# A hybrid decoder layer in fp32 on eight cores: the recurrence's weights move to ScalarE's queue, with places of their own

## The chip, the cores and the metric

The kernel runs on one Trainium2 chip, on all 8 cores at once, with no traffic between the cores. The metric is the time of one execution on the device in microseconds, that of the slowest core. Each core has TensorE (matmul, PE), VectorE (DVE), ScalarE (ACT), GpSimd (POOL) and SyncE (SP), and 16 DMA engines that bring weights from HBM into SBUF. Transfers are issued by an engine's queue: here nearly all of them by SyncE, 13 by GpSimd.

## The reference

One layer with a residual stream x of 512 positions by 2048, all in fp32:

```python
proj = x @ w_in
q, k, v, g_attn, x_rnn, g_rnn, m_attn, m_rnn = split(proj)
y_attn = (sliding_window_attention(q, k, v) * silu(g_attn)) @ w_attn_out
h = rg_lru(causal_depthwise_conv(x_rnn, conv_w, conv_b), w_r, b_r, w_i, b_i, lru_lambda)
y_rnn = (h * silu(g_rnn)) @ w_rnn_out
mixed = sigmoid(m_attn) * y_attn + sigmoid(m_rnn) * y_rnn
x = layer_norm(alpha * x + mixed @ w_out)
```

rg_lru is a gated linear recurrence h[t] = a[t] * h[t-1] + u[t] over the positions, per channel, with a and u from two sigmoid gates of 16 block-diagonal 128x128 matmuls. Attention has 16 heads of 64, 4 key heads and a window of 128.

## The kernel before

Every core makes the output of its own 64 positions. For attention it needs these and the 128 before them; for the recurrence it needs x_rnn at every earlier position, so each core computes x_rnn for a shifted sequence of 512 positions (the unknown ones are zero), and all other projections for its 64 alone.

The channels of the recurrence come in 16 tiles of 128 (t, c in the program). The weights of one tile are two "wx" units of 512 KB, wx(t, 0) and wx(t, 1), each for half of the 2048 inputs. fp32 precision comes from a split: ScalarE makes the high part of a unit (`wx_high`), VectorE the rest (`wx_low`), and TensorE three matmuls per 128x128 block in `recurrence_part` (L964 to L966), 24 per half. All other weights are "own" units of 512 KB (128 rows by 1024 columns), 208 of them: q, ga, gr, ma, mr (projections of the 64 positions), at and rn (the two branches' output weights), and out. TensorE takes such a unit straight from where it landed, with four matmuls (`own_unit`, L1018). "kv" units are keys and values.

The order is written out by hand. STEPS holds A 0 to 7 (the first two tiles over x), K 0 to 7 (keys and values), then (c, 0) to (c, 3) for c from 2 to 15, then the tail T 0 to 7. (c, 0) and (c, 2) are the two halves of tile c's recurrence matmuls; (c, 1) and (c, 3) are batches of five or six own units each. The convolution, gates, decay and scan of tile c - 1 run on ScalarE and VectorE meanwhile. HELD are units of rn that are kept for the end: they give TensorE work while the last tile goes through ScalarE and VectorE. TAIL 1 is the batch that covers most of it; in TAIL 2 a unit of rn waits for the last tile of h_own.

Every transfer stands in STREAM, the order in which SyncE issues them. Each gets one of RING = 18 places of 512 KB (`raw`), or near the end one of 16 further places over xt (`raw_more`), which come free one by one as the last tile's matmuls have read xt (`prefix_used`). SLOT is the place of each item and BEFORE_IT the item that had it; the loop over STREAM assigns the place that is planned to be free first. On SyncE, `slot_free` waits until that former item is used up (an own unit by TensorE, a wx unit by VectorE's split), and everything behind it in the order waits too. After wx(a, 1) SyncE also waits for gate_lo_ready, a - 1, and issues the 128 KB of gate weights of tile a (L409).

Of the kernel before, what the change touches and what calls it, by code (L numbers as in the profile page):

```python
# [7 lines left out]
ALU = mybir.AluOpType  # L8
# [43 lines left out]
BEFORE += [(("rn", p), k) for p in range(2) for k in range(HK - 2 * p)]  # L52
HELD = [(("rn", p), k) for p in range(2) for k in range(HK - 2 * p, KT - 2)]
# [102 lines left out]
free = [(-1, i, None) for i in range(RING)]  # L156
free += [(DONE["rec", KT - 1, k // HK] - (HK - 1 - k % HK) / HK, RING + k, ("prefix", k, 0)) for k in range(KT)]
for item in STREAM:
    free.sort(key=lambda f: f[:2])
    _, slot, before = free.pop(0)  # L160
    SLOT.append(slot)
    BEFORE_IT.append(before)
    free.append((free_after(item), slot, item))
# [10 lines left out]
def hybrid_layer(nc, first_units, x_units, kv_units, wx_units, own_units, gate_units, lasting, passing, one_hot,  # L174
                 ln, out):
    with ExitStack() as ctx:
# [43 lines left out]
        g_rnn = sb("g_rnn", [P, 2, CHUNK])  # L220
        attn_t = sb("attn_t", [P, AT_K, OWN])
# [32 lines left out]
        sig_mr = sb("sig_mr", [P, 2, CHUNK])  # L254
# [15 lines left out]
        raw_landed = [sem(f"raw_landed{i}") for i in range(RING + KT)]  # L270
# [44 lines left out]
        def raw_of(item):  # L315
            slot = SLOT[AT[item]]
            return raw[:, slot, :] if slot < RING else raw_more[:, slot - RING, :]
# [44 lines left out]
        def _(sp_eng):  # L362
            def slot_free(s):

                before = BEFORE_IT[s]
                if before is None:
                    return
                kind, a, b = before
                if kind == "x":
                    sp_eng.wait_ge(x_lo_ready, x_number(UK * a + 1))  # L370
                elif kind == "first":
                    sp_eng.wait_ge(wx_lo_ready, 2 * a + 2)
                elif kind == "wx":
                    sp_eng.wait_ge(wx_lo_ready, wx_number(a, b))
                elif kind == "kv":
                    sp_eng.wait_ge(items_done, DONE["keys", a, 0])
                elif kind == "prefix":
                    if a % HK < HK - 1:
                        sp_eng.wait_ge(prefix_used, a - a // HK + 1)
                    else:  # L380
                        sp_eng.wait_ge(items_done, DONE["rec", KT - 1, a // HK])
                else:
                    sp_eng.wait_ge(items_done, DONE[before])

            for s, item in enumerate(STREAM):
# [16 lines left out]
                slot_free(s)  # L402
                sp_eng.dma_start(raw_of(item), src).then_inc(landed_sem(item), 16)  # L403
# [33 lines left out]
        def _(act):  # L437
# [33 lines left out]

            def convolution_begin(t):
                act.wait_ge(items_done, DONE["first", XU - 1, 0] if t < 2 else DONE["rec", t, 1])
                if t == 0:
                    act.wait_ge(lasting_landed, 16)
                if t >= 2:
                    act.wait_ge(gated_x, t)
                A(xc_of(t)[:, :], xr_bank[:, t % 2, :], ACT.Identity, scale=chan_sb[:, t, 3:4], bias=chan_sb[:, t, 4:5]  # L478
                  ).then_inc(conv_begun, 1)
# [41 lines left out]
            def group_sigmoid(g):  # L521
# [5 lines left out]
                elif kind == "mr":  # L527
                    act.wait_ge(attn_saved, 2)
                    A(sig_mr[:, p, :], own_bank[:, bank, :], ACT.Sigmoid).then_inc(bank_read[bank], 1)
# [11 lines left out]
            for step in STEPS:  # L541
# [17 lines left out]
                elif c == "K":  # L559
# [8 lines left out]
                    if j == 6:  # L568
                        wx_high(2, 0)
                elif j == 0 and c != "T":  # L570
# [4 lines left out]
                    wx_high(c, 1)  # L575
                    if c == 2:
# [12 lines left out]
                elif j == 2 and c != "T":  # L589
                    if c + 1 < KT:  # L590
                        wx_high(c + 1, 0)
                    if c == ATT:
# [24 lines left out]
        def _(dve):  # L617
# [184 lines left out]
            def merge(p):  # L802
                dve.wait_ge(items_done, DONE["own", ("rn", p), KT - 1])
                dve.wait_ge(*read_of(("mr", p)))
                V.tensor_tensor(mixed[:, p, :], misc[:, p, :], sig_mr[:, p, :], ALU.mult).then_inc(yr_ready, 1)
# [481 lines left out]
```

## Time and profile before

| | |
|---|---|
| time, median of 3 runs | 444.55 us (443.87 to 444.83) |
| the profiled execution | 443.41 us |
| span of its slowest core (core 1) | 441.6 us |
| spans of the other cores | 439.4 to 441.0 us (core 6 439.8, core 7 441.0) |
| TensorE busy | 426.5 us (97%) |
| VectorE, ScalarE busy | 206.9 us, 202.2 us |
| moved by the DMA engines, core 1 | 139.59 MB, mean 316 GB/s |
| granted TensorE clock, core 1 | 0.993 |

The span is the time from a core's first to its last instruction. The page gives busy time by engine and in forty slices of about 11 us; the other views are cut from the same trace: busy time in chosen stretches, the chain of work that ended last followed back from the end, who waited for whom, and the issues of transfers with their time to landing. PE is TensorE's matmuls, PEld its weight loads, SPq SyncE's sequencer. Times are in us from the start of the core's span.

### The profile page before, as it was taken

How to read it: one execution, taken by the hardware profiler on the slowest of the kernel's cores; microseconds unless marked ns; L12 is line 12 of the kernel's file. 1: busy time of each engine (PE TensorE's matmuls, PEld its weight loads, DVE VectorE, ACT ScalarE, POOL GpSimd, SP SyncE). 2: the span in 40 equal slices, each digit the busy share in tenths (PEclk: the TensorE clock that was granted, in tenths of full speed). 3: DMA queues.
4: the chain of work that ended last, by engine and by line, in shares of the span. 5: the costliest groups of instructions: out<-in, count | busy, mean ns of one | idle time of the engine just before them, and what ended most of it. 6: DMA issues, size and time to landing. Idle time of an engine off the chain costs nothing.

```text
span 441.6 us, 5047 instructions; the slowest of 8 cores (439.4 to 441.6 us)
## 1 busy us (share of the span) xinstructions
PE 426.5 (97%) x1916; PEld 240.4 (54%) x1916; DVE 206.9 (47%) x325; ACT 202.2 (46%) x262; POOL 7.2 (2%) x17
## 2 busy tenths in 40 slices
PE   7899999999999999999999999999999999999983
PEld 4585455566656555655656565656565655543320
DVE  3747634745836361535453444525252525552003
ACT  3635357653644454464544445435345445661000
POOL 0000030000000001000000000000000000000000
PEclk9999999999999999999999999999999999999997
DMA  7999999999999999999999999999999999999981
GB/s 211 331 326 336 334 277 343 334 340 330 309 332 344 332 310 292 346 336 334 341 311 341 325 342 306 341 342 324 327 319 315 315 322 317 329 344 336 329 270 52
DMA packets 40611, 139.59 MB, mean 316 GB/s; under 512 B 4635, under 2 KB 7100, under 8 KB 40588
## 3 DMA queue, kind: packets, MB, share of 16 engines
q1 hardware_dynamic: 39788, 137.14, 94.6%
q0 software_dynamic: 800, 2.15, 1.8%
q8 instruction: 15, 0.25, 0.3%
q14 instruction: 8, 0.07, 0.0%
HBM read 138.43 MB, written 0.84 MB: 315 GB/s over the span
## 4 chain that ended last, share of the span: by engine, by line
PE 85%; DMA 7%; DVE 3%; ACT 2%; SPq 1%; issue 1%; DVEq 0%; ACTq 0%
PE own_bank L1018 32%; PE xr_bank L964 14%; PE xr_bank L965 12%; PE xr_bank L966 12%; DMA raw<-own_units 4%; PE misc L1018 4%; DMA raw<-x_units 3%; PE own_bank L999 2%; PE gate_bank L1030 2%; PE gate_bank L1031 2%; PE gate_bank L1029 2%; SPq L403 1%; PE misc L990 1%; PE misc L992 1%; PE misc L991 1%
## 5 line engine op out<-in xcount | busy, mean ns | idle before, releaser
L1018 PE MATMUL own_bank<-raw,x_own 128*64 128x512 f32 x512 | 115.4, 596 | 0.0
L964 PE MATMUL xr_bank<-xt,wx_hi 128*128 128x512 f32 x239 | 96.8, 405 | 3.4 <-DVE xt L643 2.1
L965 PE MATMUL xr_bank<-xt,wx_hi 128*128 128x512 f32 x239 | 93.5, 391 | 0.0
L966 PE MATMUL xr_bank<-xt,wx_lo 128*128 128x512 f32 x239 | 93.2, 390 | 0.0
L1018 PEld LDWEIGHTS own_bank<-raw,x_own 128*64 128x64 f32 x512 | 34.8, 137 | 66.9 <-issue 66.9
L964 PEld LDWEIGHTS xr_bank<-xt,wx_hi 128*128 128x128 f32 x239 | 44.8, 187 | 34.3 <-issue 20.1
L663 DVE SCALAR_TENSOR_TENSOR xc<-xr_bank,lasting_sb,xc 128x511 f32<-128x511 f32 (+2 forms) x45 | 33.7, 748 | 47.5 <-ACT xc L478 46.4
L655 DVE TENSOR_TENSOR wx_lo<-raw,wx_hi 128x1024 fp32r<-128x1024 f32 x29 | 35.4, 1222 | 36.5 <-ACT wx_hi L470 36.4
L966 PEld LDWEIGHTS xr_bank<-xt,wx_lo 128*128 128x128 f32 x239 | 44.9, 188 | 9.9
L965 PEld LDWEIGHTS xr_bank<-xt,wx_hi 128*128 128x128 f32 x239 | 44.9, 188 | 8.4
L478 ACT ACTIVATE xc<-xr_bank,lasting_sb 128x512 f32<-128x512 f32 x15 | 11.7, 778 | 73.1 <-PE xr_bank L966 73.1
L677 DVE TENSOR_TENSOR drive<-drive,xc 128x512 f32<-128x512 f32 x15 | 10.4, 693 | 65.5 <-ACT drive L499 65.5
L497 ACT ACT_TABLE_LOAD x16 | 20.5, 1283 | 28.5 <-DVE norm L697 28.5
L497 ACT ACTIVATE rec<-gate_bank,lasting_sb 128x512 f32<-128x512 f32 x16 | 11.0, 690 | 47.6 <-PE gate_bank L1031 47.6
L470 ACT ACTIVATE wx_hi<-raw 128x1024 fp32r<-128x1024 f32 x29 | 30.3, 1044 | 0.3 <-DMA raw<-wx_units 0.2
L1018 PE MATMUL misc<-raw,h_own 128*64 128x512 f32 x124 | 27.8, 595 | 0.8 <-DVE h_own L704 0.8
L508 ACT ACT_TABLE_LOAD x16 | 20.5, 1283 | 0.3
L512 ACT ACT_TABLE_LOAD x16 | 20.5, 1283 | 0.3
L697 DVE TENSOR_TENSOR_SCAN norm<-rec,drive 128x512 f32<-128x512 f32 x16 | 19.6, 1225 | 1.7
L1018 PE MATMUL own_bank<-raw,mixed_t 128*64 128x512 f32 x68 | 16.3, 600 | 2.0 <-DMA raw<-own_units 1.8
L1018 PEld LDWEIGHTS misc<-raw,h_own 128*64 128x64 f32 x124 | 8.5, 137 | 17.5 <-issue 15.9
L462 ACT ACTIVATE kv_hi<-raw 128x1024 fp32r<-128x1024 f32 (+1 forms) x9 | 8.6, 962 | 17.4 <-DMA raw<-kv_units 11.7
(175 smaller groups left out, 415.4 us busy)
## 6 DMA issues: line engine op xcount, KB each, us to landing
raw<-own_units SPq DMA_DIRECT2D x192, 512.0 KB, 17.2
raw<-wx_units SPq DMA_DIRECT2D x30, 512.0 KB, 15.5
raw_more<-own_units SPq DMA_DIRECT2D x16, 512.0 KB, 18.6
raw<-kv_units SPq DMA_DIRECT2D x8, 512.0 KB, 17.8
raw<-x_units SPq DMA_DIRECT2D x7, 512.0 KB, 14.0
gate_raw<-gate_units SPq DMA_DIRECT2D x16, 128.0 KB, 16.5
raw<-first_units SPq DMA_DIRECT2D x3, 512.0 KB, 6.9
ln_gb<-ln POOLq DMA_DIRECT2D x4, 256.0 KB, 9.9
```

The lines of the kernel that those rows point to most:

```text
L470: A(split_of(t)[0][:, h, :], raw_of(("wx", t, h)), ACT.Copy).then_inc(wx_hi_ready, 1)
L478: A(xc_of(t)[:, :], xr_bank[:, t % 2, :], ACT.Identity, scale=chan_sb[:, t, 3:4], bias=chan_sb[:, t, 4:5]).then_inc(conv_begun, 1)
L497: A(rec[:, t % NR, :], gate_bank[:, 0, :], ACT.Sigmoid, bias=chan_sb[:, t, 5:6]).then_inc(sig_r_ready, 1)
L508: A(rec[:, t % NR, :], rec[:, t % NR, :], ACT.Exp, scale=scales[:, 0, t:t + 1]).then_inc(decay_ready, 1)
L512: A(norm[:, :], norm[:, :], ACT.Sqrt).then_inc(norm_ready, 1)
L655: V.tensor_tensor(lo[:, h, :], raw_of(("wx", t, h)), hi[:, h, :], ALU.subtract).then_inc(wx_lo_ready, 1)
L663: V.scalar_tensor_tensor(xc_of(t)[:, back:S], xr_bank[:, t % 2, 0:S - back], chan_sb[:, t, 3 - back:4 - back], xc_of(t)[:, back:S], ALU.mu ...
L697: V.tensor_tensor_scan(norm[:, :], rec[:, t % NR, :], drive[:, t % NR, :], 0.0, ALU.mult, ALU.add).then_inc(scan_done, 1)
L964: mm(bank, hi, xt[:, k, 0, :], start=(k == 0), stop=False)
L965: mm(bank, hi, xt[:, k, 1, :], start=False, stop=False)
L966: return mm(bank, lo, xt[:, k, 0, :], start=False, stop=(k == KT - 1))
L1018: ins = mm(bank[rows], tokens[:, k, :], weights[:, CHUNK * n:CHUNK * n + CHUNK], start=(k == 0 and kind != "out"), stop=(k == last))
```

## The change

Wx units from tile 2 on are no longer issued by SyncE but by ScalarE, with `load_weights`. They have three of the 18 places for themselves and take them in turn; ScalarE waits, before it reuses one, for the split of the wx unit three before. The first three are issued in K 1, K 4 and K 7, the others right after a `wx_high`, each for the unit three further on in the order.

All other items have the remaining 15 places of the ring, and two more of 512 KB that come free on the way: `raw_weighed`, over what attention has used, free when attn_saved is 2, and `raw_turned`, over g_rnn, free when gr_turned is 2. To make room, sig_mr is cut into two tiles, of which one lies over attn_t. And one more unit of rn (p = 1, k = 5) is held: it moves from the batches ahead of the last recurrence into TAIL 1, so the batches of five and six fall a little differently.

```diff
-BEFORE += [(("rn", p), k) for p in range(2) for k in range(HK - 2 * p)]
-HELD = [(("rn", p), k) for p in range(2) for k in range(HK - 2 * p, KT - 2)]
+BEFORE += [(("rn", p), k) for p in range(2) for k in range(HK - 3 * p)]
+HELD = [(("rn", p), k) for p in range(2) for k in range(HK - 3 * p, KT - 2)]
...
-free = [(-1, i, None) for i in range(RING)]
+
+WX_PLACES = 3
+free = [(-1, i, None) for i in range(RING - WX_PLACES)]
 free += [(DONE["rec", KT - 1, k // HK] - (HK - 1 - k % HK) / HK, RING + k, ("prefix", k, 0)) for k in range(KT)]
+
+free += [(DONE["rec", ATT + 3, 0], RING + KT, ("weighed", 2, 0)),
+         (DONE["rec", TURNED_AT["gr", 1][0], TURNED_AT["gr", 1][1] // 2] + 0.1, RING + KT + 1, ("turned", 2, 0))]
 for item in STREAM:
+    if item[0] == "wx" and item[1] >= 2:
+        SLOT.append(RING - WX_PLACES + (2 * item[1] + item[2] - 4) % WX_PLACES)
+        BEFORE_IT.append(None)
+        continue
...
+                elif kind == "weighed":
+                    sp_eng.wait_ge(attn_saved, a)
+                elif kind == "turned":
+                    sp_eng.wait_ge(gr_turned, a)
...
-                slot_free(s)
-                sp_eng.dma_start(raw_of(item), src).then_inc(landed_sem(item), 16)
+                if kind != "wx" or a < 2:
+                    slot_free(s)
+                    sp_eng.dma_start(raw_of(item), src).then_inc(landed_sem(item), 16)
...
+            def load_weights(n):
+
+                if n >= 2 * (KT - 2):
+                    return
+                t, h = n // 2 + 2, n % 2
+                if n >= WX_PLACES:
+                    act.wait_ge(wx_lo_ready, wx_number(2, 0) + n - WX_PLACES)
+                act.dma_start(raw_of(("wx", t, h)), wx_units[2 * t + h]).then_inc(landed_sem(("wx", t, h)), 16)
+
...
+                    if j in (1, 4, 7):
+                        load_weights(j // 3)
...
                     wx_high(c, 1)
+                    load_weights(2 * (c - 2) + WX_PLACES)
...
                     if c + 1 < KT:
                         wx_high(c + 1, 0)
+                    load_weights(2 * (c - 2) + 1 + WX_PLACES)
```

## Rows read from the trace of the kernel before

**Rows 1.** The page: busy us (share) by engine; DMA share in 40 slices.

```profile
PE 426.5 (97%) x1916; PEld 240.4 (54%) x1916; DVE 206.9 (47%) x325; ACT 202.2 (46%) x262; POOL 7.2 (2%) x17
...
DMA  7999999999999999999999999999999999999981
```

**Rows 2.** Cores 1, 7: us, busy PE, PEld, DVE, ACT, POOL; clock, DMA, GB/s.

```profile
60.00:390.00 330.00, 330.00 (x1506) 192.40 (x1504) 157.69 (x234) 168.82 (x220) 2.08 (x4) 1.00 1.00 326
390.00:402.00 12.00, 11.24 (x62) 3.83 (x56) 5.69 (x9) 5.90 (x8) 0.00 (x0) 1.00 1.00 342
402.00:430.00 28.00, 26.55 (x124) 8.50 (x120) 2.08 (x3) 0.70 (x2) 0.00 (x0) 1.00 0.95 313
...
390.00:402.00 12.00, 11.26 (x77) 5.07 (x77) 5.56 (x10) 7.08 (x8) 0.00 (x0) 1.00 0.98 342
402.00:430.00 28.00, 28.00 (x136) 9.47 (x134) 3.12 (x5) 1.19 (x2) 0.00 (x0) 1.00 0.99 330
```

**Rows 3.** Chain that ended last, core 1: start us, us, what.

```profile
397.80 0.24 DVE h_own L704
...
414.92 17.86 DMA raw<-own_units
...
432.91 1.09 PE own_bank L1018 x4
```

**Rows 4.** The same chain on cores 6 and 7; core 7's first late place.

```profile
410.09 20.70 DMA raw<-own_units
...
408.95 23.32 PE own_bank L1018 x108
...
372.58 3.07 SPq L403 DMA_DIRECT2D raw_more<-own_units  x5
```

**Rows 5.** SyncE's waits, 200 to 370 us, core 1: us in total, times, longest.

```profile
SPq L403 <- PE own_bank L1018: 83.9, 55, 5.9
...
SPq L409 <- DVE gate_lo L668: 7.6, 7, 1.3
```

**Rows 6.** SyncE's issues: start us, us; below, KB and median landing us, 365:370.

```profile
343.28 0.33 SPq L403 DMA_DIRECT2D raw<-wx_units  x1
...
345.28 24.28 SPq L403 DMA_DIRECT2D raw<-own_units  x17
...
370.11 3.07 SPq L403 DMA_DIRECT2D raw_more<-own_units  x5
...
raw<-own_units SPq DMA_DIRECT2D x5, 512.0 KB, 9.4
```

**Rows 7.** Columns as in rows 2, core 1: the DMA rate by stretch.

```profile
200.00:300.00 100.00, 100.00 (x441) 57.45 (x441) 46.01 (x71) 47.55 (x59) 0.00 (x0) 1.00 1.00 331
300.00:345.00 45.00, 45.00 (x198) 25.92 (x196) 19.50 (x28) 22.13 (x28) 0.00 (x0) 1.00 0.99 320
345.00:370.00 25.00, 25.00 (x110) 14.00 (x107) 11.12 (x17) 12.44 (x16) 0.00 (x0) 1.00 0.98 318
```

**Rows 8.** GpSimd's queue, 52 to 62 us: KB each, median landing us.

```profile
probs<-bias_rows POOLq DMA_DIRECT2D x8, 96.0 KB, 9.1
```

**Rows 9.** q15's transfer and TensorE's batch, cores 1, 6; core 1's split.

```profile
L403 SPq DMA_DIRECT2D raw<-own_units x1: 959/959/959, 51.4 to 51.4; - x1
...
DMA to landing us min/median/max: 22.1/22.1/22.1
...
71.14 5.37 PE L1018 MATMUL own_bank<-raw,x_own 128*64 128x512 f32 x24
...
62.86 1.05 ACT L470 ACTIVATE wx_hi<-raw 128x1024 fp32r<-128x1024 f32 x1
...
L403 SPq DMA_DIRECT2D raw<-own_units x1: 977/977/977, 51.4 to 51.4; - x1
...
DMA to landing us min/median/max: 23.5/23.5/23.5
...
70.78 5.37 PE L1018 MATMUL own_bank<-raw,x_own 128*64 128x512 f32 x24
```

More of the change, by code:

```diff
@@ L219, in hybrid_layer @@
         decay_sq = sb("decay_sq", [P, S])
-        g_rnn = sb("g_rnn", [P, 2, CHUNK])
-        attn_t = sb("attn_t", [P, AT_K, OWN])
+        gates_place = ExitStack()
+        g_rnn = sb("g_rnn", [P, 2, CHUNK], where=gates_place)
+        gates_place.close()
+        raw_turned = sb("raw_turned", [P, UNIT])
+        attn_place = ExitStack()
+        attn_t = sb("attn_t", [P, AT_K, OWN], where=attn_place)
+        attn_place.close()
+        sig_mr0 = sb("sig_mr0", [P, CHUNK])
         gate_raw = sb("gate_raw", [P, 2, 2 * P])
@@ L253, in hybrid_layer @@
         ln_gb = sb("ln_gb", [P, 2, 2, CHUNK])
-        sig_mr = sb("sig_mr", [P, 2, CHUNK])
+        raw_weighed = sb("raw_weighed", [P, UNIT])
+        sig_mr1 = sb("sig_mr1", [P, CHUNK])
+        sig_mr = sig_mr0, sig_mr1
         q_tok = g_rnn[:, 0, :]
@@ L268, in hybrid_layer @@
         scores = misc[:, :, :].rearrange("p a (h k) -> p (a h) k", h=2)[:, :, 0:KEYS]
-        raw_landed = [sem(f"raw_landed{i}") for i in range(RING + KT)]
+        raw_landed = [sem(f"raw_landed{i}") for i in range(RING + KT + 2)]
         items_done = sem("items_done")
@@ L316, in raw_of @@
             slot = SLOT[AT[item]]
+            if slot >= RING + KT:
+                return (raw_weighed, raw_turned)[slot - RING - KT][:, :]
             return raw[:, slot, :] if slot < RING else raw_more[:, slot - RING, :]
@@ L528, in group_sigmoid @@
                     act.wait_ge(attn_saved, 2)
-                    A(sig_mr[:, p, :], own_bank[:, bank, :], ACT.Sigmoid).then_inc(bank_read[bank], 1)
+                    A(sig_mr[p][:, :], own_bank[:, bank, :], ACT.Sigmoid).then_inc(bank_read[bank], 1)
                 elif kind == "ga":
@@ L804, in merge @@
                 dve.wait_ge(*read_of(("mr", p)))
-                V.tensor_tensor(mixed[:, p, :], misc[:, p, :], sig_mr[:, p, :], ALU.mult).then_inc(yr_ready, 1)
+                V.tensor_tensor(mixed[:, p, :], misc[:, p, :], sig_mr[p][:, :], ALU.mult).then_inc(yr_ready, 1)
                 dve.wait_ge(yr_ready, p + 1)
```

## The prediction

> **What bounds the kernel now.** Start with the page's busy times and its forty slices [rows 1]: TensorE is busy 97% of the span and the DMA engines read 9 tenths in every slice but the first and the last two. Neither view says which of the two sets the end, so the stretches come next. From 60 to 390 us TensorE is busy in all 330.00 us [rows 2], so up to there it alone sets the pace and the transfers keep up. From 390 to 402 us it idles 12.00 - 11.24 = 0.76 us, and from 402 to 430 us it idles 28.00 - 26.55 = 1.45 us on core 1, the slowest, and nothing on core 7, the next slowest [rows 2].
>
> The chain of waits tells what those gaps are. The 0.76 us end when h_own of the last channel tile is written (397.80 + 0.24 = 398.04) [rows 3]. The rest is in the last pieces: a transfer of own_units issued at 414.92 lands 17.86 us later, and TensorE's last unit (four matmuls, 1.09 us) begins at 432.91, then 441.6 - 434.0 = 7.6 us of layer norm and store to the end [rows 3]. Core 6 ends in the same way, waiting 20.70 us for its last transfer, while core 7's chain is TensorE alone: 108 matmuls from 408.95 to 432.27 without a break [rows 4]. So the end is set by the last landing on most cores, and on core 7 TensorE is as late.
>
> The landing of the last unit depends on when places open. Before 370 us SyncE (SP) mostly waits for a unit to be used up: 83.9 us on TensorE's units between 200 and 370 us, and 7.6 us on the gate's split [rows 5]. At 370.11 the first of the 16 places over xt opens, and from there SP issues far ahead [rows 6]. How many are in flight shows in the time to landing: 9.4 us for the units issued between 365 and 370 us [rows 6], 17.86 us for the last, issued with all places open [rows 3]. The rate follows: 331 GB/s from 200 to 300 us, 320 and 318 in 300:345 and 345:370, and 342 in 390:402 [rows 2, 7]. With few transfers in flight the DMA engines lose 3 to 5% of their rate, and that loss comes back at the end as a later last landing.
>
> **The change part by part.** The execution shown took 443.41 us, 1.14 us under the median of 444.55; its slowest core spans 441.6 us. I make the sum on the span and move the median by the same amount.
>
> *Places.* Before, 18 places serve own units and wx units alike. SP's own order alternates one wx unit with five or six own units, so beyond what TensorE works on there are mostly 16 own and 2 wx units. After, own units have 15; one more comes when attention is weighed (attn_saved 2, in step (6, 0)), and one when the gates are turned at step (7, 3); the wx units have 3 for themselves. From then on that is 17 own and 3 wx. Once the last wx unit has been split before (343.28 its issue, then 17 own issues in a row [rows 6]), that kernel has 17 own places as well, for the place of wx(15, 1) stays out of the order until the late places. So the extra places act from about 210 to 360 us and are gone at 370: at the start of the last recurrence both kernels have issued the same number of units. What can be won is only what the engines move in addition in between. If 300:345 ran at 331 instead of 320 GB/s, that is 45 x 11/331 = 1.5 us; if 345:370 did as well, 25 x 13/331 = 1.0 us more. I take 1.0 us for the last landing, because the later stretch has the same places as before; the bounds are 0 (the engines were 98 to 99% busy in both stretches [rows 7], so nothing need be won) and 2.5 us.
>
> *The held unit.* rn1's unit 5 moves from ahead of the last recurrence to TAIL 1, behind it. A unit is four matmuls, and a batch of six units takes 5.37 us [rows 9], so 0.88 to 0.90 us each. The last chain of ScalarE and VectorE starts 0.88 us earlier, TensorE has 0.88 us more to do under it, and the 0.76 us wait for h_own is filled. TensorE gains 0.76 us; the unit's transfer is moved nowhere. On the cores that wait for the last landing that gain turns into a longer wait there and is worth nothing by itself. Its bounds are 0 and 0.76.
>
> *ScalarE's issues.* 28 transfers leave SP and go into ScalarE's program. On SP an issue with room in the queue takes 0.33 us [rows 6], so 28 x 0.33 = 9.2 us of a ScalarE that is busy 202.2 of 441.6 us [rows 1]. The first three stand in K 1, 4 and 7, the others behind a wx split. What is queued behind it is gate_sigmoids, or softmax_exp or the begin of a convolution; TensorE never waits for these from 60 to 390 us [rows 2], and no issue stands in the last chain (the last is in step (14, 0)). The added wait on wx_lo_ready names a split that VectorE did half a step earlier, so it is over when it is reached. Cost 0, up to 0.33 us in one stage if the cover fails. SP loses its waits for wx splits but keeps the one for the gate's split (7.6 us, at most 1.3 at a time [rows 5]). With 17 own places it comes to that wait earlier and stays in it longer, but what it could not issue meanwhile it would not have had before either. Cost 0.
>
> *Who is overtaken.* This is the item that can turn the sign. Before, a wx unit stands in SP's order. After, it goes onto another queue. The trace has one more queue to judge by, GpSimd's: its eight pieces of 96 KB land in 9.1 us [rows 8], while SP's unit issued in the same microseconds needs 22.1 [rows 9]. So a transfer on a queue of its own overtakes what SP has issued. The Trainium skill (DMA: Bandwidth & Descriptors, Queues, rings and completion order) says that each DMA engine goes round robin between the queue rows that have work; the GpSimd rows agree, and no run here shows it for ScalarE's queue yet.
>
> In steady state the overtaking moves a few landings by 1.5 us and hurts nobody, but there is a narrow place early. The unit of q with k = 15 is issued at 51.4 and lands 22.1 us later, at 73.5, on core 1. TensorE's batch of six runs from 71.14 for 5.37, so its sixth unit starts at 75.6: a slack of 2.1 us. On core 6 it lands at 51.4 + 23.5 = 74.9 for a start at 70.78 + 4.45 = 75.2, a slack of 0.3 [rows 9]. Before, wx(3, 0) and wx(3, 1) come behind this unit in SP's order. After, ScalarE issues wx(3, 0) in K 7 and wx(3, 1) in step (2, 0), right after the split at 62.86 [rows 9]. Both land ahead of q15. A unit of 0.524 MB takes 1.6 us at 326 GB/s [rows 2], so two overtaking units cost 3.2 us: a stall of 1.1 us on core 1 and 2.9 on core 6, at most. The lower bound is 0, if ScalarE's transfers do not overtake. Core 7 has no such row here; its first late place opens 372.58 - 370.11 = 2.5 us after core 1's [rows 4, 6], TensorE being late there, so its slack is rather larger than core 1's. I take 0.5 us for it, between 0 and 1.1.
>
> How much of a stall reaches the end? Core 7 is the row for that: its late places open at 372.58 instead of 370.11, yet its last unit starts at about 432.3 and core 1's at 432.91 [rows 3, 4, 6], because transfers get ahead while TensorE is late. I take half on core 1, 0.5, and two thirds on core 6, 1.9, whose transfers were no earlier than the others'.
>
> *The sum.* Core 1: 441.6 - 1.0 (places) + 0.5 (stall) = 441.1. Core 7: 441.0 - 0.74 (held unit) + 0.5 = 440.8. Core 6: 439.8 - 0.7 + 1.9 = 441.0. The slowest is 441.1, 0.5 us less than now: 444.55 - 0.5 = 444.0 us. There is a floor: without any stall core 7, TensorE-bound, still has 441.0 - 0.74 = 440.3, so this execution can win 1.3 us at most.
>
> The Trainium skill (same page, Issuing engines are not separate DMA queues) has a rule against this change: transfers of all issuing engines run on the same 16 DMA engines, so another queue wins no bandwidth. By that rule, the trace agrees: the share is 98 to 100% in every stretch [rows 7]. The sum above takes no bandwidth from the queue, only from the places.
>
> **The rivals.**
> 1. *The gain arrives whole.* The early stall is small (the wx units land late enough, or q15 has its slack), the added places win 1.5 us or more, and the cores come down to TensorE's pace. For it: the three timed runs are 0.5 to 1.4 us over the one shown, so the lateness of the last landing is often larger than here. Against it: the places are equal again from 360 us on. 444.55 - 1.5 = 443.0; with all 2.5 us 442.0.
> 2. *The overtaking decides: slower.* Two or more wx units jump ahead of q12 to q15 and ga0 to ga5 on a core that has 0.3 us of slack, and the stall of 2.9 us arrives whole while the places win little. Core 6: 439.8 + 2.9 - 0.7 = 442.0; a core like core 1 with core 6's slack: 441.6 + 2.9 - 0.7 = 443.8. That is +0.4 to +2.2 us on the span, for which I name 446.0. It decides once the stall on the slowest core is over about 1.9 us.
> 3. *The change does nothing.* The DMA engines are full either way, the last landing stays at 432.8, and TensorE's 0.76 us turns into waiting: 444.5. By the skill's rule above that is the whole answer.
> 4. *Two queues lower the rate.* Nothing in this trace shows two 512 KB streams at once. One per cent of the 370 us up to the late places would be 3.7 us of transfer, of which the engines' reserve eats part: 447.
>
> **How the numbers follow.** About 0.2% (0.9 us) is what a measurement of this kernel can tell from no change. The forecast, 444.0 with its own range 443.7 to 445.4, has 0.35; rival 3, 444.5, has 0.12; rival 1 has 0.29; rival 2 has 0.19; rival 4 has 0.05. Faster by over 0.2% is rival 1 and the lowest edge of the forecast, 0.31; slower is rivals 2 and 4 and a little of the forecast's upper edge, 0.25; the rest, 0.44, is within. The range leaves out the best case below 442.6 and what is over 446.2.
>
> **What would show each step.** (a) A TensorE wait for raw<-own_units between 71 and 88 us: present and 0.5 to 3 us if wx units overtake. (b) The time to landing of ScalarE's wx issues: under 10 us if they overtake, near SP's own if not. (c) The wait for h_own at 398 us gone. (d) In 300:345 a rate near 331 GB/s and no longer 320. (e) The last landing 1 us earlier relative to the first issue onto raw_more. (f) A gate wait of SP of several us per step from 210 us on. I am wrong if the rate in 300:345 stays and the end moves nevertheless, if TensorE gets waits between 90 and 370 us, or if the rate of the whole falls.

## The result, and the profile after

The changed kernel takes 447.76 us (median of 12 runs, 446.73 to 449.11) where the kernel before takes 444.89 us (12 runs): a ratio of 1.0060, with a 95% interval of 1.0042 to 1.0078. It is slower by 2.9 us. The forecast was 444.0 us, between 442.6 and 446.2, with 0.25 on slower: it was wrong, and what happened is nearest to its second rival, but larger than that rival's 446.0. Every ratio in this document is taken from executions in which each core was granted 0.98 or more of the TensorE clock; six further runs (nogate_late_held, after_again, and first tries of the three mended kernels and of the late places alone) met a chip on which most cores were granted 0.90 to 0.97 and the kernel before took 475 to 476 us, and they answer nothing.

The profiled execution's slowest core spans 445.8 us (core 3); the others 441.6 to 445.6. First its page, the parts that answer to [rows 1], and the DMA queues and issues, of which the second queue is new:

```profile
PE 427.5 (96%) x1916; PEld 239.7 (54%) x1916; DVE 206.9 (46%) x325; ACT 201.7 (45%) x262; POOL 7.3 (2%) x17
...
DMA  7999999999999999999999999999999799999991
...
q1 hardware_dynamic: 35756, 122.45, 84.7%
q10 hardware_dynamic: 4032, 14.68, 10.0%
...
raw<-own_units SPq DMA_DIRECT2D x177, 512.0 KB, 16.8
raw<-wx_units ACTq DMA_DIRECT2D x28, 512.0 KB, 8.6
```

ScalarE's queue (q10) carries 14.68 MB. Its transfers land in 8.6 us (median) while SP's own units need 16.8. In the DMA line one slice has fallen to 7 that was full before.

The stretches of core 3, with the columns of [rows 2]:

```profile
40.00:66.00 26.00, 25.35 (x110) 12.84 (x107) 14.80 (x31) 9.38 (x11) 4.96 (x9) 1.00 1.01 316
66.00:95.00 29.00, 27.10 (x119) 15.33 (x118) 15.05 (x24) 18.30 (x23) 0.00 (x0) 1.00 1.01 311
300.00:345.00 45.00, 45.00 (x200) 25.93 (x198) 19.44 (x28) 21.20 (x27) 0.00 (x0) 1.00 0.97 311
345.00:355.00 10.00, 10.00 (x45) 5.93 (x46) 6.54 (x10) 5.85 (x7) 0.00 (x0) 1.00 0.77 254
355.00:370.00 15.00, 15.00 (x69) 7.83 (x69) 4.85 (x7) 7.92 (x11) 0.00 (x0) 1.00 0.98 309
390.00:402.00 12.00, 12.00 (x80) 5.40 (x80) 5.56 (x10) 7.08 (x8) 0.00 (x0) 1.00 0.99 334
```

TensorE, which the kernel before kept busy without a break from 60 to 390 us [rows 2], and on all cores from 40 to 95 us, now idles 26.00 - 25.35 = 0.65 us and 29.00 - 27.10 = 1.90 us early on. From 300 to 345 us the rate is 311 GB/s where [rows 7] had 320 (means of the cores 314 and 321), and in the ten microseconds after 345 it is 254, with the engines 77% busy. The wait for h_own (12.00 - 11.24 = 0.76 us in [rows 2]) is gone: 12.00 of 12.00.

TensorE's batch of step (2, 1) on core 3 (start us, us, what, idle before and its cause), which answers to the batches in [rows 9]:

```profile
71.98 1.94 PE L1055 MATMUL own_bank<-raw,x_own 128*64 128x512 f32 x8
75.07 1.08 PE L1055 MATMUL own_bank<-raw,x_own 128*64 128x512 f32 x4 [1.15 <-DMA raw<-own_units]
76.49 1.08 PE L1055 MATMUL own_bank<-raw,x_own 128*64 128x512 f32 x4 [0.34 <-DMA raw<-own_units]
77.77 1.08 PE L1055 MATMUL own_bank<-raw,x_own 128*64 128x512 f32 x4 [0.20 <-DMA raw<-own_units]
79.05 1.08 PE L1055 MATMUL own_bank<-raw,x_own 128*64 128x512 f32 x4 [0.20 <-DMA raw<-own_units]
```

Before, the six units ran in one piece of 5.37 us. Now q12 to q15 are each waited for. Why is in the landings: q15, issued at 49.6, took 29.4 us, and beside it stand the transfers issued between 52 and 62 us:

```profile
L427 SPq DMA_DIRECT2D raw<-own_units x1: 3646/3646/3646, 49.6 to 49.6; - x1
...
DMA to landing us min/median/max: 29.4/29.4/29.4
...
raw<-own_units SPq DMA_DIRECT2D x6, 512.0 KB, 29.1
probs<-bias_rows POOLq DMA_DIRECT2D x8, 96.0 KB, 11.1
raw<-wx_units ACTq DMA_DIRECT2D x1, 512.0 KB, 11.9
```

q15 needed 22.1 us on core 1 before [rows 9], and 21.8 on core 3, where it landed at 72.5 us; now it lands at 79.0, 6.5 us later. The wx unit on ScalarE's queue lands in 11.9 us, about as fast as GpSimd's small pieces, and SP's units pay for it. This is the overtaking. The Trainium skill's rule of a round robin between queue rows (DMA: Bandwidth & Descriptors, Queues, rings and completion order) fits what ScalarE's queue does here, 8.6 us beside 16.8.

Then SyncE's waits (us in total, times, longest), over the whole execution and, in the third line, from 200 to 370 us as in [rows 5], and its issues around 345 us:

```profile
SPq L427 <- PE own_bank L1055: 143.4, 95, 8.2
SPq L433 <- DVE gate_lo L705: 62.3, 11, 9.7
...
SPq L433 <- DVE gate_lo L705: 56.3, 7, 9.7
...
338.43 0.33 SPq L427 DMA_DIRECT2D raw<-own_units  x1
348.48 0.33 SPq L433 DMA_DIRECT2D gate_raw<-gate_units  x1
348.85 0.44 SPq L427 DMA_DIRECT2D raw_turned<-own_units  x1
```

The gate wait is 62.3 us over the whole execution, up to 9.7 at a time; from 200 to 370 us it is 56.3, where it was 7.6 before. In one of these waits SP issues nothing from 338.8 to 348.48 us, and just behind it the engines fall to 77%.

The end of the chain is like [rows 3], 4.2 us later:

```profile
418.30 18.63 DMA raw_more<-own_units
437.06 1.09 PE own_bank L1055 x4
```

### The profile page after: what moved, and what is told of

Read it like the earlier page. It is cut to its first block, busy times and chain, and to the rows that moved or that the text cites. A ratio compares the mean times of both kernels' runs of the same rounds, so it can differ in the third digit from the quotient of the medians.

```text
span 445.8 us, 5047 instructions; the slowest of 8 cores (441.6 to 445.8 us)
## 1 busy us (share of the span) xinstructions
PE 427.5 (96%) x1916; PEld 239.7 (54%) x1916; DVE 206.9 (46%) x325; ACT 201.7 (45%) x262; POOL 7.3 (2%) x17
## 3 DMA queue, kind: packets, MB, share of 16 engines
q10 hardware_dynamic: 4032, 14.68, 10.0%
## 4 chain that ended last, share of the span: by engine, by line
PE 82%; DMA 14%; DVE 1%; SPq 1%; ACT 0%; issue 0%; DVEq 0%; ACTq 0%
PE own_bank L1055 30%; PE xr_bank L1001 13%; PE xr_bank L1002 12%; PE xr_bank L1003 12%; DMA raw<-own_units 7%; PE misc L1055 6%; DMA raw_more<-own_units 4%; DMA raw<-x_units 3%; PE gate_bank L1066 2%; PE gate_bank L1067 2%; PE gate_bank L1068 2%; SPq L427 1%; PE own_bank L1036 1%; PE misc L1094 1%; PE misc L1116 0%; PE own_bank L1045 0%
## 5 line engine op out<-in xcount | busy, mean ns | idle before, releaser
L1055 PE MATMUL own_bank<-raw,x_own 128*64 128x512 f32 x484 | 111.0, 598 | 1.9 <-DMA raw<-own_units 1.9
L1055 PEld LDWEIGHTS own_bank<-raw,x_own 128*64 128x64 f32 x484 | 32.3, 136 | 65.9 <-issue 60.1
L511 ACT ACTIVATE xc<-xr_bank,lasting_sb 128x512 f32<-128x512 f32 x15 | 11.6, 775 | 76.8 <-PE xr_bank L1003 76.8
L1055 PE MATMUL misc<-raw,h_own 128*64 128x512 f32 x108 | 24.5, 594 | 0.0
L1055 PE MATMUL own_bank<-raw,mixed_t 128*64 128x512 f32 x60 | 14.4, 599 | 2.7 <-DMA raw<-own_units 2.7
L860 DVE BATCH_NORM_STATS2 stats<-own_bank 128x6 f32<-128x512 f32 x2 | 1.4, 698 | 30.9 <-PE own_bank L1055 30.9
## 6 DMA issues: line engine op xcount, KB each, us to landing
raw<-own_units SPq DMA_DIRECT2D x177, 512.0 KB, 16.8
```

The source lines that it names most:

```text
L1055: ins = mm(bank[rows], tokens[:, k, :], weights[:, CHUNK * n:CHUNK * n + CHUNK], start=(k == 0 and kind != "out"), stop=(k == last))
```

## Experiments

All ratios are to the kernel before, run on the same chips. To see where time goes I use one more table, worked out from the issues and landings in the traces, as a mean over the eight cores of the one profiled execution of each kernel. "Early idle" is 55 us less TensorE's busy time in 40:95. "First late place" is the issue of the first transfer onto raw_more. "Left" counts the 512 KB transfers that have not landed by then; it is the sum of those not yet issued, a number that is the same on all eight cores and follows from the places and the order alone, and those in flight. The last landing is about the first late place plus left times 1.54 to 1.62 us. Each row is one execution, and the first two rows are the same kernel: a difference of 1.3 us in the last landing says nothing.

| kernel | ratio (95%) | early idle | first late place | left = not issued + in flight | last landing |
|---|---|---|---|---|---|
| before, as shown above | 1 | 0.00 | 370.4 | 38.8 = 33 + 5.8 | 431.2 |
| before_again | 0.9997 (0.9975 to 1.0018) | 0.14 | 370.6 | 39.6 = 33 + 6.6 | 432.5 |
| late_places_alone | 0.9996 (0.9975 to 1.0017) | 0.01 | 370.2 | 40.4 = 31 + 9.4 | 432.5 |
| late_and_held | 1.0002 (0.9981 to 1.0022) | 0.01 | 369.1 | 41.3 = 32 + 9.3 | 432.7 |
| wx_from_sp | 1.0009 (0.9990 to 1.0028) | 0.05 | 369.2 | 40.4 = 34 + 6.4 | 432.2 |
| order_alone | 1.0015 (0.9998 to 1.0033) | 1.60 | 372.7 | 38.5 = 33 + 5.5 | 433.1 |
| early_sp_unheld | 1.0013 (0.9987 to 1.0039) | 0.13 | 370.3 | 39.9 = 33 + 6.9 | 432.4 |
| early_from_sp | 1.0021 (0.9999 to 1.0042) | 0.13 | 369.6 | 41.0 = 34 + 7.0 | 433.3 |
| both_mended | 1.0022 (1.0003 to 1.0040) | 0.62 | 370.9 | 39.4 = 34 + 5.4 | 433.7 |
| after_unheld | 1.0028 (1.0010 to 1.0046) | 1.59 | 372.8 | 38.5 = 33 + 5.5 | 433.7 |
| gate_from_act | 1.0044 (1.0023 to 1.0066) | 2.31 | 372.9 | 38.6 = 34 + 4.6 | 435.3 |
| after | 1.0060 (1.0042 to 1.0078) | 2.03 | 372.1 | 40.6 = 34 + 6.6 | 434.9 |
| queue_alone | 1.0063 (1.0039 to 1.0087) | 2.02 | 373.2 | 40.0 = 35 + 5.0 | 437.2 |
| nogate_before | 0.9981 (0.9952 to 1.0010) | 0.00 | 370.7 | 38.6 = 33 + 5.6 | 431.5 |

A second table, from the same executions, says when the transfers fall behind: the bytes that the DMA engines have moved by a given time, as a mean over the cores, less than in before_again, in us of transfer at 327 GB/s.

| kernel | by 120 us | by 300 us | by 345 us | by 370 us |
|---|---|---|---|---|
| before, as shown above | -0.4 | -1.1 | -0.5 | -0.2 |
| wx_from_sp | 0.2 | 0.2 | 0.0 | 0.1 |
| early_from_sp | 0.3 | 0.5 | 0.7 | 1.2 |
| order_alone | 0.2 | 0.4 | 1.4 | 1.8 |
| after_unheld | 0.3 | 0.9 | 1.5 | 1.8 |
| gate_from_act | 0.6 | 1.3 | 1.4 | 2.4 |
| after | 0.1 | 0.7 | 2.2 | 3.9 |
| queue_alone | 0.3 | 2.0 | 3.2 | 4.2 |

The stall is over by 95 us, but the changed kernel's transfers fall behind only after 300 us, from 0.7 us by then to 3.9 by 370 us. In that stretch SP waits for places, and I read it so: TensorE is late by what it lost early, and frees its places that much later. 1.4 us of it fall between 345 and 355 us, at the end of the long gate wait and just behind it.

### The first four wx units from SyncE

```diff
-                if kind != "wx" or a < 2:
+                if kind != "wx" or a < 4:
+                    if item == ("wx", 3, 1):
+                        sp_eng.wait_ge(wx_lo_ready, wx_number(2, 0))
                     slot_free(s)
...
-                if n >= 2 * (KT - 2):
+                if n >= 2 * (KT - 2) or n < 4:
                     return
```

> The changed kernel, except that the first four wx units from tile 2 on, wx(2, 0) to wx(3, 1), are issued by SyncE in its order (into the same three places); ScalarE issues the other 24. Theory 1 (the early stall, caused by wx(3, 0) and wx(3, 1) overtaking q12 to q15, goes to the end whole): TensorE's waits for q12 to q15 between 71 and 80 us are gone, and the time falls from 447.8 by 2 to 3 us to about 445. Theory 2 (the loss is made later, by SyncE standing in the gate wait with own units behind it while the DMA engines run dry from 300 to 370 us): the stall goes but the end moves by under 1 us, 447 or more. Theory 3 (two queues cost rate everywhere): nothing changes.

The ratio is 1.0021, so 0.4% of the 0.6% goes, 1.7 us. The two intervals only touch. Early idle falls from 2.03 to 0.13 us. On its slowest core, 6, the stretches 66:95 and 345:355 read:

```profile
66.00:95.00 29.00, 28.41 (x128) 17.16 (x127) 15.15 (x23) 17.77 (x22) 0.00 (x0) 1.00 1.01 327
...
345.00:355.00 10.00, 10.00 (x46) 6.38 (x44) 5.22 (x9) 5.09 (x8) 0.00 (x0) 1.00 0.86 249
```

Theory 1 holds for most of the loss, though 1.7 us is under its 2 to 3: 24 wx units still come from ScalarE's queue, only the four early ones do not, and the stall is all but gone. Which of the four matter this run does not tell. Theory 3, a loss of rate by two queues, could not have given that. A low share behind 345 us stays (0.86 here), so it has another cause. SP's gate wait is still 55.5 us.

### The gate transfers from ScalarE

```diff
-                if kind == "wx" and b == 1 and a >= 2:
-                    sp_eng.wait_ge(gate_lo_ready, a - 1)
-                    sp_eng.dma_start(gate_raw[:, a % 2, :], gate_units[a]).then_inc(gate_landed[a % 2], 16)
...
                     load_weights(2 * (c - 2) + WX_PLACES)
+                    for a in ((2, 3) if c == 2 else (c + 1,)):
+                        if a < KT:
+                            act.wait_ge(gate_lo_ready, a - 1)
+                            act.dma_start(gate_raw[:, a % 2, :], gate_units[a]).then_inc(gate_landed[a % 2], 16)
```

> The changed kernel, except that the 14 gate transfers of 128 KB and their wait for the gate split go from SyncE to ScalarE, right behind its wx issue in step (c, 0), for tile c + 1. Theory 2 (SyncE's gate wait, 62.3 us in sum, lets the DMA engines run dry): the DMA share in 345:355 returns from 0.74 to 0.80 to about 0.95 or more, and the time falls by 1.5 to 2.5 us to about 446. Theory 1 (the early stall is the whole loss, because TensorE sets the pace after it): the wait is gone but the end moves by under 0.7 us.

Core 5, its slowest:

```profile
66.00:95.00 29.00, 26.72 (x113) 14.71 (x112) 14.94 (x24) 18.18 (x23) 0.00 (x0) 0.94 1.02 309
...
345.00:355.00 10.00, 10.00 (x45) 5.70 (x44) 6.54 (x10) 5.86 (x7) 0.00 (x0) 1.00 0.96 306
355.00:370.00 15.00, 15.00 (x68) 8.67 (x68) 3.38 (x5) 6.39 (x9) 0.00 (x0) 1.00 0.93 296
```

The share in 345:355 is back at 0.96, so the hole there was SP's gate wait: that part is shown. What it costs is not. The ratio is 1.0044, 0.7 us less than the changed kernel, with overlapping intervals; the early stall is no smaller than in the changed kernel (29.00 - 26.72 = 2.28 us in this stretch), and the engines now have a smaller hole in 355:370. In the changed kernel's own execution the hole is 1.4 us of transfer, by the means of the cores (267.8 GB/s in 345:355 for 314.7 in before_again), and it is not made up by 370 us.

### Both together

```diff
-                if n >= 2 * (KT - 2):
+                if n >= 2 * (KT - 2) or n < 4:
...
-                    sp_eng.dma_start(gate_raw[:, a % 2, :], gate_units[a]).then_inc(gate_landed[a % 2], 16)
...
+                            act.dma_start(gate_raw[:, a % 2, :], gate_units[a]).then_inc(gate_landed[a % 2], 16)
```

> The changed kernel with both edits: the first four wx units from SyncE, and the gate transfers from ScalarE. If theories 1 and 2 are separate costs, they add up: 447.8 - 2.5 - 2 = 443 to 444, that is 0.3% faster than the kernel before. If both are one shortage of transfers at the end seen twice, the two together give no more than the better one alone, about 445.

1.0022, no better than the first edit alone. The costs do not add up, and the changed kernel so mended is still no faster than the kernel before.

### The parts one by one

The two late places alone, in the ring of 18 as before, all transfers from SyncE:

```diff
-free = [(-1, i, None) for i in range(RING - WX_PLACES)]
+free = [(-1, i, None) for i in range(RING)]
...
-    if item[0] == "wx" and item[1] >= 2:
-        SLOT.append(RING - WX_PLACES + (2 * item[1] + item[2] - 4) % WX_PLACES)
-        BEFORE_IT.append(None)
-        continue
...
-                if kind != "wx" or a < 2:
+                if True:
...
-                if n >= 2 * (KT - 2):
-                    return
+                return
...
-BEFORE += [(("rn", p), k) for p in range(2) for k in range(HK - 3 * p)]
-HELD = [(("rn", p), k) for p in range(2) for k in range(HK - 3 * p, KT - 2)]
+BEFORE += [(("rn", p), k) for p in range(2) for k in range(HK - 2 * p)]
+HELD = [(("rn", p), k) for p in range(2) for k in range(HK - 2 * p, KT - 2)]
```

> The kernel before with the two late places alone: 18 shared places, all transfers from SyncE in its order, the held units as before. If more places help at all, the rate in 300:345 rises from 320 towards 331 GB/s and the time falls by 0.5 to 1.5 us against the kernel before. If the places are not what limits, or SyncE's gate wait takes them back, the time is that of before within 0.2%.

0.9996: nothing that these runs can tell. The slowest core, 1:

```profile
300.00:345.00 45.00, 45.00 (x198) 25.93 (x196) 19.54 (x29) 22.12 (x28) 0.00 (x0) 1.00 0.99 326
345.00:355.00 10.00, 10.00 (x46) 6.42 (x42) 5.35 (x9) 4.20 (x6) 0.00 (x0) 1.00 0.99 328
```

The rate in 300:345 rises as expected, 326 GB/s for 320 in [rows 7], and the end does not move. But before_again, the kernel before profiled anew, has 327 there on its slowest core, so even this rise need not be the places':

```profile
300.00:345.00 45.00, 45.00 (x200) 25.95 (x198) 19.50 (x28) 22.11 (x28) 0.00 (x0) 1.00 1.00 327
```

> The kernel before, unchanged, profiled beside the others of this study, for the rates of the DMA engines and the count of units still to land when the first late place opens. The time is 444.9 within 0.2%. If the 0.5 to 1% lower DMA rate that the experiments showed from 70 to 200 us (327 to 330 GB/s for 331) belongs to the chip and the hour, this one shows it as well; if it belongs to ScalarE's queue, this one is at 331.

Its last landing is 1.3 us later than in the execution that the forecast read (432.5 for 431.2), and its rate from 70 to 200 us is 329.4 GB/s for 331.2. That was a lucky execution, and the lower rate of the experiments is no cost of the second queue that these runs could tell.

Why two more places win nothing is in the table. With them SP has two units fewer still to issue at the first late place (31 for 33), but 9.4 in flight for 6.6: the units are issued sooner and land no sooner.

The late places and the held unit (the edit above without its change to BEFORE and HELD):

> The kernel before with the two late places and the one more held unit: 18 shared places, all transfers from SyncE. With the late places alone it ran like before (0.9996). If the held unit costs, because one transfer more is issued only behind the start of the last recurrence, this is 0.1 to 0.3% slower than before. If the filled wait for h_own (0.74 us) counts, 0.1% faster. If the last landing alone sets the end and the unit moves nothing of it, the same within 0.1%.

1.0002. The first late place opens 1.1 us earlier, 0.9 unit more is left by then, and the last landing is where it was. So the held unit does what it says to TensorE: the wait for h_own is filled (12.00 of 12.00 us in 390:402 on every core). It does move its transfer, for one unit more is still to issue at the first late place (32 for 31), but the place opens that much earlier and the last landing stays.

Everything of the change but the queue, the wx units in three places of their own and in SP's order:

```diff
-                if kind != "wx" or a < 2:
+                if kind == "wx" and 2 * a + b - 4 >= WX_PLACES:
+                    sp_eng.wait_ge(wx_lo_ready, wx_number(2, 0) + 2 * a + b - 4 - WX_PLACES)
+                if True:
                     slot_free(s)
...
-                if n >= 2 * (KT - 2):
-                    return
+                return
```

> The changed kernel, except that SyncE issues all wx units again, in its order and into the same three places of their own, waiting for the split of the unit three before. No queue of their own, everything else of the change kept. If the 0.2% that stays after the early stall is mended belongs to ScalarE's queue (rate, just-in-time issues), this runs like the kernel before, 444.9 or a little less. If it belongs to the cutting of the ring into 15 and 3, to the gate wait or to the held unit, it stays near 446. A TensorE stall between 71 and 80 us would be against theory 1, since nothing overtakes here.

1.0009, with no early stall, and clear of the changed kernel's 1.0042 to 1.0078. So nearly the whole loss needs the queue; with the two late places beside it, the cutting of the ring costs nothing that these runs can tell.

The reverse, the queue and its three places without late places and without the held unit:

```diff
-free += [(DONE["rec", ATT + 3, 0], RING + KT, ("weighed", 2, 0)),
-         (DONE["rec", TURNED_AT["gr", 1][0], TURNED_AT["gr", 1][1] // 2] + 0.1, RING + KT + 1, ("turned", 2, 0))]
...
-HELD = [(("rn", p), k) for p in range(2) for k in range(HK - 3 * p, KT - 2)]
+HELD = [(("rn", p), k) for p in range(2) for k in range(HK - 2 * p, KT - 2)]
```

> The kernel before with the wx units on ScalarE's queue and in three places of their own, without the two late places and without the held unit. Theory 1: the early stall is there as in the changed kernel (TensorE waits for q12 to q15), and the whole loss of 0.6% with it, 447.5 to 448.5. If the late places gave anything in the changed kernel, this one is up to 1 us slower than it. If the loss came from the late places or the held unit, it is near 445.

1.0063, the whole loss again, and the latest last landing of all, 437.2 (six executions, of which the profiled one is the slowest). But this kernel has only 15 places for own units to the end, and so two more units still to issue at the first late place than the kernel before (35 for 33). The same ring with all transfers from SyncE was not run, so how much of this loss is the queue's and how much the smaller ring's is not shown. And the changed kernel with its late places but without the held unit (the second hunk of this diff alone):

> The changed kernel without the one more held unit. If the held unit costs, the time falls from 447.8 by 0.5 to 1 us. If TensorE's 0.74 us only turns into waiting for the last landings, as it looks in the trace after, the time stays at 447.8 within 0.5, and the wait for h_own is back.

1.0028. It differs from queue_alone by the two late places, which win 0.35% in this layout (medians of the same session: 446.31 and 448.77 us) though they win nothing in the ring of 18: here they bring the units still to issue from 35 down to 33. From the changed kernel it differs by the held unit, which would so cost 0.3%, with intervals that overlap; but beside the shared ring it cost nothing, and with the early stall mended as well the pair is 1.0021 and 1.0013:

> The changed kernel with the first four wx units from SyncE and without the one more held unit. If the held unit has a cost of its own (the changed kernel without it came out 0.3% faster), it adds to what the mended stall gave: 1.0021 - 0.003 = 0.999 to 1.000 of before. If the held unit cost only beside the stall, this stays at 1.002.

What the held unit costs in the changed kernel stays open. The share in 345:355 was 0.90 without it and 0.81 with it, as means over the cores, but each is one execution. Whether the low share is the changed kernel's own or that execution's is open too.

### Two wx units moved forward in SP's own order

The kernel before, with wx(3, 0) and wx(3, 1) moved forward in SP's own order. The gate wait and the gate transfer of tile 3 stand right behind wx(3, 1) in the program, so they move forward with it:

```diff
-        if (c, j) != (KT - 1, 2):
+        if (c, j) != (KT - 1, 2) and (c, j) not in ((2, 2), (3, 0)):
             STREAM.append(("wx", c, 1) if j == 0 else ("wx", c + 1, 0))
+        if (c, j) == (2, 0):
+            STREAM += [("wx", 3, 0), ("wx", 3, 1)]
```

> The kernel before, with one change of order: wx(3, 0) and wx(3, 1) are issued right behind wx(2, 1), ahead of q10 to q15 instead of behind them. No second queue, no places of their own, no late places. Theory 1 (overtaking as such makes the early stall, and the stall reaches the end): TensorE waits 1 to 3 us for q12 to q15, and the time rises by 1.5 to 2.5 us to about 447. If the stall belongs to the second queue in another way than by order, this one runs like before.

TensorE's batch on core 3:

```profile
71.81 1.08 PE L1020 MATMUL own_bank<-raw,x_own 128*64 128x512 f32 x4
73.09 1.08 PE L1020 MATMUL own_bank<-raw,x_own 128*64 128x512 f32 x4 [0.20 <-DMA raw<-own_units]
74.37 1.08 PE L1020 MATMUL own_bank<-raw,x_own 128*64 128x512 f32 x4 [0.20 <-DMA raw<-own_units]
76.19 1.08 PE L1020 MATMUL own_bank<-raw,x_own 128*64 128x512 f32 x4 [0.73 <-DMA raw<-own_units]
77.81 1.08 PE L1020 MATMUL own_bank<-raw,x_own 128*64 128x512 f32 x4 [0.54 <-DMA raw<-own_units]
79.25 1.08 PE L1020 MATMUL own_bank<-raw,x_own 128*64 128x512 f32 x4 [0.37 <-DMA raw<-own_units]
```

A stall in the same place, 1.60 us in the mean, with no second queue. But it is not by order alone, as the edit does more than I meant. SP now comes to tile 3's gate wait ahead of q10 to q15 and stands in it for 9.1 us on core 3 (8.8 to 10.3 on the others):

```profile
42.22 5.03 SPq L405 DMA_DIRECT2D raw<-wx_units  x2
56.36 0.33 SPq L411 DMA_DIRECT2D gate_raw<-gate_units  x1
56.74 9.42 SPq L405 DMA_DIRECT2D raw<-own_units  x9
```

So q10 to q15 are issued from 56.7 us on, where the changed kernel issues q15 at 49.6. How much of the 1.60 us the two wx units make, and how much this late issue, is not shown. The run is good for another question, what a stall of this size costs in the ring of 18.

The time rises by 0.15% alone, 0.7 us, where I expected 1.5 to 2.5, and the interval includes 1. The first late place opens 2.1 us later than in before_again, 1.1 units fewer are left, and the last landing is only 0.6 us later: 33 units are still to issue in both, but only 5.5 are in flight instead of 6.6. What is made up for is that: while TensorE is late, units already issued go on landing. In queue_alone the first late place opens 2.6 us later and in flight are fewer as well, 5.0, but two more are still to issue, so 0.4 unit more is left instead of fewer, each takes 1.60 us instead of 1.56, and the last landing is 4.7 us later (one execution each).

### Fewer bytes

The kernel before without the gate transfers of tiles 2 to 15.

```diff
-                if kind == "wx" and b == 1 and a >= 2:
-                    sp_eng.wait_ge(gate_lo_ready, a - 1)
-                    sp_eng.dma_start(gate_raw[:, a % 2, :], gate_units[a]).then_inc(gate_landed[a % 2], 16)
...
-                act.wait_ge(gate_landed[t % 2], 16 * (t // 2 + 1))
+                act.wait_ge(gate_landed[t % 2], 16)
```

> The kernel before without the 14 gate transfers of tiles 2 to 15 (1.84 MB of 139.6) and without SyncE's wait ahead of them; the gates are computed from the weights of tiles 0 and 1. If the transfers set the end, as the waits in the tail say, the time falls by up to 1.84 MB / 0.33 = 5.6 us, but not under TensorE's own pace, which I put at 1.3 to 2 us under before: 443 to 443.6. If TensorE set the end already, nothing is won.

0.9981, 0.8 us less by the ratio and 1.4 by the medians, and the interval includes 1. The slowest core, 0:

```profile
300.00:345.00 45.00, 45.00 (x198) 25.92 (x196) 19.54 (x29) 22.10 (x28) 0.00 (x0) 1.00 0.98 313
345.00:355.00 10.00, 10.00 (x45) 5.95 (x42) 6.33 (x10) 4.83 (x6) 0.00 (x0) 1.00 0.91 297
```

1.84 MB fewer are 5.6 us of transfer, and about 1 us of it shows at most. The rate in 300:345 goes down (313 GB/s for 327), and 38.6 units are left at the first late place. The three kernels with 33 units still to issue that are either late or short of bytes (order_alone, after_unheld, nogate_before) all come to 38.5 or 38.6. I read this as a floor that the places set, 33 and some five and a half in flight, above which the kernel before, with 39.6 in its second execution, stands by one unit, 1.6 us. The floor differs with the layout: queue_alone stands at 35 + 5.0.

Whether more places help once there are fewer bytes stays open.

## Why the prediction was wrong, point by point

*What bounds the kernel.* Held. The last landing sets the end on most cores. The runs put it more sharply: it is the issue of the first late place plus 1.54 to 1.62 us for each unit left, and left is the units still to issue, fixed by places and order (33 before), and those in flight (4.6 to 9.4).

*Places.* I took 1.0 us for the last landing. It was 0: late_places_alone is at 0.9996, and in the changed kernel the rate in 300:345 went down, from 320 to 311 GB/s. The bound of 0 that I named was the value. One premise failed outright: I wrote that at the start of the last recurrence both kernels have issued the same number of units. The changed one has 34 still to issue, the one before 33; after_unheld has 33, so the one more is the held unit. The 320 that I wanted to raise to 331 was partly that one execution: another of the same kernel had 327.

*The held unit.* Right as to TensorE: the 0.76 us are filled, and as the text said that is worth nothing on cores that wait for a landing. That its transfer is moved nowhere was wrong, by the 34 for 33 just named. By itself this cost nothing in the ring of 18 (late_and_held 1.0002).

*ScalarE's issues.* Held: 28 of 0.33 us, and ScalarE's busy time is 201.7 us.

*SP's gate wait: right in its direction, its price open.* I wrote that SP comes to it earlier and stays longer, and "Cost 0". It came to 62.3 us, up to 9.7 at a time where 1.3 was the longest, and the DMA share fell to 0.77 in 345:355; with the wait moved away it was 0.96. That a wait of this length leaves a hole in the transfers is the part that the working overlooked. But a long gate wait is neither enough for the loss nor needed for one of this size. A good part of it comes with the late places, in the ring of 18 as well: 28.0 us in late_places_alone and 37.6 in late_and_held, at 0.9996 and 1.0002 (slowest core of each). And queue_alone, at 1.0063, has 12.8 us of it, for 11.6 in the kernel before. What the hole costs at the end lies between nothing and the 1.4 us of transfer named above; gate_from_act gained 0.7 us, not clear of noise.

*Who is overtaken.* The mechanism was right: ScalarE's transfers land in 8.6 us, q12 to q15 are waited for, and with the four early units back in SP's order the stall is gone. The size was off, the first step that failed. I had 1.1 us on core 1 and 0.5 on core 7, and only q15 in mind; the stall was 55.00 - 52.70 = 2.30 us on core 1 and 55.00 - 52.26 = 2.74 on core 7, and 2.03 in the mean:

```profile
40.00:95.00 55.00, 52.70 (x228) 28.36 (x225) 29.89 (x54) 27.69 (x33) 4.96 (x9) 1.00 1.00 310
...
40.00:95.00 55.00, 52.26 (x228) 28.09 (x225) 30.31 (x54) 27.75 (x34) 4.97 (x9) 1.00 1.01 308
```

I had priced the two overtaking units at 3.2 us of landing; q15 landed 6.5 us later on core 3. Why it is twice as much stays open. A part of the stall lies before q12, where on core 3 a kv unit is late as well, a wait that I had not thought of:

```profile
52.45 0.50 PE L1027 MATMUL misc<-kv_hi,xt 128*128 128x512 f32 x1 [0.65 <-DVE kv_lo L686]
```

*How much of a stall reaches the end: the step that failed most.* I took half, from core 7, whose lateness had been made up. In the ring of 18 that fits: order_alone had a stall of 1.60 us and lost 0.7, with an interval that includes nothing lost. In the changed kernel more than the whole stall arrives: 2.03 us of early idle, and a time 2.9 us longer. The transfers show it where they wait for places: 0.7 us behind by 300 us, 3.9 by 370. Core 1, to which I had added 0.5 us for the stall, went from 441.6 to 445.4. In queue_alone nothing was made up either; in after_unheld, at 1.0028, 1.2 us arrived of a stall of 1.59, about three quarters. The row I argued from belonged to the kernel before, and the change altered what such a row depends on: how many units are still to issue when the late places open, 34 in the changed kernel and 35 in queue_alone for 33. That this is what lets the whole stall through is argued and not shown: no run has the changed ring and a stall without the second queue. Nor is it shown how much the hole behind the gate wait adds.

*The sum.* Forecast on the span 441.1, measured 445.8 on the slowest core; 4.7 us off, of which 1.0 is the term for the places, 1.6 lie in the lucky execution, if one goes by the slowest cores of the kernel before (441.6 and, anew, 443.2), and the rest is the stall and what came with it.

*The rivals.* The first did not come in any form. The fourth, a rate lowered by two queues, has nothing for it: from 70 to 200 us early_from_sp, with 24 units on ScalarE's queue, moved 329.6 GB/s (mean of the cores) and before_again, with none, 329.4. The rule of the Trainium skill that another issuing engine adds no bandwidth (DMA: Bandwidth & Descriptors, Issuing engines are not separate DMA queues) agrees with these two. The changed kernel moved 327.0 there, but by 300 us it had moved only 0.7 us of transfer less than before_again, less than two executions of one kernel differ (1.1). But the queue is not without effect for that: it changed the order of landing, and nearly the whole loss needs it (after 1.0060, wx_from_sp 1.0009).

## What to carry to other kernels

A lightly filled queue of its own acted as a priority here: on core 3 a wx unit issued at 56.2 us landed at 68.0, ahead of an own unit that SyncE had issued at 43.2, which landed at 70.4. So before moving one, list the units whose landing stands within a few microseconds of their use, and issue no earlier than before past that place. Whoever divides a ring should count what is still to issue at the point where the end is decided, before and after; that number follows from the program alone, and here it differed where I had called it equal. And where one in-order queue holds a rare wait for something else, see how long it stands there once the buffers let it run ahead.

## What the runs showed of the hardware that was not expected

- 512 KB on ScalarE's queue landed in 5.8 to 12.1 us on core 3, as expected, beside 16.8 us (median) for the same size on SyncE's; but SP's units of 52 to 62 us took 29.1 us, where SP's units took 22.1 before (core 1).
- The DMA share can be 0.98 at 313 GB/s and 1.00 at 327 (nogate_before and before_again, 300:345): the busy share of the engines alone does not tell that they move all they can.
- More transfers in flight did not mean an earlier landing: 9.4 instead of 6.6 at the first late place, and the last landing at 432.5 us in both (late_places_alone, before_again).
- Two executions of one kernel differed by 0.5% in DMA rate from 70 to 200 us (331.2 and 329.4 GB/s, mean of the cores) and by 1.3 us in the last landing, more than most edits here.
